# A two-layer transformer trunk on eight cores: attention scores in plain fp32 on row halves, with the mask added by VectorE

## Chip, cores and metric

The kernel runs on all 8 cores of one Trainium2 chip. Its time is the device time of the slowest core, in microseconds (us). No core talks to another: each has 128 of the 1024 tokens as its own, and computes the keys and values of all tokens that these need.

## The reference

Two layers of a decoder trunk, 1024 tokens, model width 1024, 16 heads of 64, all in float32:

```python
# layer 0: forgetting attention, then MLP
q, k, v = split(rmsnorm(h) @ w_qkv, 3)
cum = cumsum(log_sigmoid(rmsnorm(h) @ w_f + b_f))
logits = q @ k.T * 64**-0.5 + (cum[query] - cum[key])
p = softmax(where(key <= query, logits, -1e30))
h = h + (p @ v) @ w_o
h = h + square(relu(rmsnorm(h) @ w1)) @ w2          # 1024 -> 4096 -> 1024
# layer 1: pooling over the last 2, 4, 8, 16 tokens, then MLP
h = h + concat(((trailing_mean - x) @ w_pool) for each group of 256 channels) * pool_scale
h = h + square(relu(rmsnorm(h) @ w1)) @ w2
out = rmsnorm(h) * gain
```

## The kernel before, in words

**Tiling.** A core holds the 1024 tokens up to its last one and computes 144 queries (its 128 tokens and 16 ahead of them for the pooling). Activations lie transposed, channels on partitions. TensorE (PE in the profile) multiplies in a reduced-precision fp32 format at one pass a column; to keep fp32 accuracy each operand is split into a high part, made by ScalarE (ACT), and a low part, made by VectorE (DVE) by subtraction, and each product is three: high x high, low x high, high x low. So is every weight unit of 128 x 1024 (`split_until`, L511 and L802). Weights stream from HBM through a ring of 4 slots of SBUF in the attention and of 16 behind it; SyncE (SP) issues one DMA a unit once the unit 4 (or 16) before it is used up. A few small products are plain fp32 (F32 operands), which the program issues as two instructions each: the sums of squares (L1326), the gate's cumulative sums (L1340, L1341), the softmax sums (L1240), the product of probabilities and values (L1285).

**Attention** goes by 8 pairs of heads. One pair of heads fills the 128 partitions: head 0 on partitions 0 to 63, head 1 on 64 to 127. The order of work on each engine is written out by hand. For pair p TensorE runs (L1346 and after):

- `scores(p)`: for each of 8 key tiles of 128 keys, three products of 128x128 keys with 288 columns of queries. The queries lie in a block-diagonal tile, head 0's 144 in the upper partitions and head 1's 144 in the lower, zeros elsewhere, so one product gives both heads. The last two tiles add the causal mask with a fourth product, identity x mask (L1266). Between the tiles stand the key-projection products of the next pair (`key_step`, 3 of 512 columns a tile, L1206 to L1208). Scores rotate over PSUM banks 0 to 3, one bank a tile.
- `sums(p-1)`: two plain fp32 products of all-ones with the added-up probabilities, one a head, into bank 7.
- `queries(p+1)`, `keys(p+1, 1)`: the rest of the next pair's projections; the second half of the keys goes to bank 3 (`K1_BANK`).
- `weighted_values(p-1)`: 8 key tiles x 2 heads, plain fp32; each head's 64 output rows are half of the array's columns (L1285), into bank 6.
- after pairs 2 and 4 eight `values` tiles of two more pairs; in pair 7 the value products stand where the key products were.

ScalarE turns each score tile into logits (L600, one instruction a head with scale and decay bias, counted by `s_used`), copies keys (L532) and queries (L539, L547), makes high parts, and takes the exponential (L611, two halves a pair). VectorE takes the maximum over key tiles (L933, three steps), adds the low parts of the keys (L823) and queries (L838), subtracts the maximum that GpSimd (POOL) reduced over partitions (L938, two halves), inverts the sums (L910), adds up the probabilities (L952, three steps), scales the output (L918) and takes its low part (L922). In its loop over pairs the order is: maximum(p), output's low part (p-2), weight splits, keys, queries, subtractions(p), keys, inverse(p-1), sums(p), output(p-1).

The gate's cumulative sums give the decay columns `ncol` (L905), once, ahead of the first logits; their product is in bank 7.

**Around it.** In the head, the input arrives in pieces, and TensorE computes the first values tile by tile as the pieces' parts get ready (L1305 to L1311 for the first row of 128 channels, L1317 to L1319 for the others). Behind the attention come the output projection, the MLP (L1291, L1294), the pooling layer (`pool_product`, `pool_windows` L1445 to L1448) and the last MLP (L1493 to L1495 up, L1526 to L1528 down). Between the pool products and windows, and behind the fifth window, TensorE waits for bands and for the MLP's input. `hid1_part` (L1106) makes the low part of the last MLP's hidden values.

Of the kernel before, what the change touches and what calls it, by code (L numbers as in the profile page):

```python
# [30 lines left out]
T = 1024  # L31
# [54 lines left out]

FIRST_LIMIT = 8
# [35 lines left out]
def build(nc, weights, w_vg, x_t, x_own, b_f, gains, pool_scale, key_cols, mask, tri_in, ident_in, band_in, band_halo_in,  # L123
          gain_out, out):
    ctx = ExitStack()
    with ctx:
# [11 lines left out]
        ident_r = at("ident_r", [P, P], F32R, 512)  # L138
        ones = at("ones", [P, P], F32, 1024)
        mask_r = at("mask_r", [P, 2 * Q2], F32R, 1536)  # L140
# [25 lines left out]
        k_hi = at("k_hi", [P, T], F32R, VK + 16 * KB)  # L166
        k_lo = at("k_lo", [P, T], F32R, VK + 20 * KB)
# [8 lines left out]
        mask_f32 = at("mask_f32", [P, 2 * Q2], F32, LP + 33 * KB)  # L176
# [5 lines left out]
        q_hi = [at(f"q_hi{i}", [P, Q2], F32R, HT + 1152 * i) for i in range(2)]  # L182
        q_lo = [at(f"q_lo{i}", [P, Q2], F32R, HT + 2304 + 1152 * i) for i in range(2)]
# [7 lines left out]
        q_f32 = at("q_f32", [P, QN], F32, SC + 9216)  # L191
        diag = at("rstd_diagonals", [P, 2 * P], F32, SC)

# [59 lines left out]
        consts_ready, q_zeroed, e_zeroed = sem("consts_ready"), sem("q_zeroed"), sem("e_zeroed")  # L253
# [8 lines left out]
        scale_done, k_hi_done, k_lo_done = sem("scale_done"), sem("k_hi_done"), sem("k_lo_done")  # L262
        q_half_done, q_step, q_hi_done, q_lo_done = (sem(n) for n in ("q_half_done", "q_step", "q_hi_done", "q_lo_done"))
        s_full, s_used = sem("s_full"), sem("s_used")
# [33 lines left out]
        K1_BANK, COL_BANK = 3, 7  # L298
# [15 lines left out]
        PV_BANKS = [6] * (PAIRS - 1) + [4]  # L314
# [75 lines left out]
        def _(sp):  # L390
            def load_unit(u):
# [12 lines left out]
                else:  # L404
# [6 lines left out]
                    elif b == 3:  # L411

                        sp.wait_ge(s_full, NT * PAIRS)
# [18 lines left out]
            sp.dma_start(mask_f32[:, :], mask).then_inc(mask_s, 16)  # L432
# [25 lines left out]
        def _(gp):  # L458
            gp.memset(ones[:, :], 1.0).then_inc(consts_ready, 1)
            for i in range(2):  # L460
                gp.memset(q_hi[i][:, :].bitcast(F32), 0.0).then_inc(q_zeroed, 1)
                gp.memset(q_lo[i][:, :].bitcast(F32), 0.0).then_inc(q_zeroed, 1)
# [40 lines left out]
        def _(act):  # L503
# [25 lines left out]
            def k_part(p, c):  # L529
                n = PROJ["k", p, c]  # L530
                act.wait_ge(proj_full, n + 1)
                act.activation(k_hi[:, c * HALF:(c + 1) * HALF], bank(proj_bank(n)), ACT.Copy).then_inc(k_hi_done, 1)  # L532
# [7 lines left out]

            def q_high(p):
                act.wait_ge(q_step, 2 * p + 2)
                if p == 0:
                    act.wait_ge(q_zeroed, 4)
                for half in range(2):
                    r = slice(half * HD, (half + 1) * HD)
                    act.activation(q_hi[p % 2][r, half * QN:(half + 1) * QN], q_f32[r, :], ACT.Copy).then_inc(q_hi_done, 1)  # L547
# [22 lines left out]
            act.wait_ge(mask_s, 16)  # L570
            act.wait_ge(ident_s, 16)
            act.activation(mask_r[:, :], mask_f32[:, :], ACT.Copy).then_inc(consts_ready, 1)
            act.activation(ident_r[:, :], ident[:, :], ACT.Copy).then_inc(consts_ready, 1)
# [18 lines left out]
            q_high(0)  # L592
            k_part(0, 1)

            def logits(p, t):
                s = NT * p + t
                act.wait_ge(s_full, s + 1)
                for half in range(2):
                    c0 = (s % 4) * HALF + half * QN
                    act.activation(logit[p % 2][:, t * Q2 + half * QN:t * Q2 + (half + 1) * QN], ps[:, c0:c0 + QN], ACT.Identity,  # L600
# [25 lines left out]
            q_high(1)  # L626
# [11 lines left out]
            q_high(2)  # L638
# [4 lines left out]
            for p in range(2, PAIRS):  # L643
# [5 lines left out]
                if p < PAIRS - 1:  # L649
# [4 lines left out]
                    q_high(p + 1)  # L654
# [139 lines left out]
        def _(dve):  # L794
# [25 lines left out]
            def k_part(p, c):  # L820
                dve.wait_ge(k_hi_done, 2 * p + c + 1)
# [86 lines left out]
            def inverse_sums(p):  # L908
                dve.wait_ge(sum_full, p + 1)
                dve.reciprocal(row_inv[:, :], bank(7, QN)).then_inc(inv_done, 1)  # L910
# [735 lines left out]
```

## Time and profile before

| what | value |
|---|---|
| median of 3 runs | 523.49 us (522.33 to 523.67) |
| the profiled execution | 523.02 us |
| its span, slowest core (6) | 521.2 us |
| spans of the 8 cores | 518.4 to 521.2 us |
| TensorE products busy | 503.0 us, 96% |
| TensorE weight loads busy | 461.0 us, 88% |
| VectorE, ScalarE, GpSimd busy | 360.1, 339.6, 22.7 us |
| chain that ended last, by engine | PE 72%, DVE 17%, DMA 5%, idle issue 2%, ACT 2% |

The span is the time from the first to the last instruction of a core; 1.8 us of the execution lie outside it. Busy times overlap, as the engines run side by side. "PEclk" is the share of 2.4 GHz that TensorE was granted; 0.50 is 1.2 GHz. The durations of TensorE's instructions overlap in its pipeline, so the time that one costs is the distance between the ends of two, not its duration.

### The profile page before, as it was taken

How to read it: one execution, taken by the hardware profiler on the slowest of the kernel's cores; microseconds unless marked ns; L12 is line 12 of the kernel's file. 1: busy time of each engine (PE TensorE's matmuls, PEld its weight loads, DVE VectorE, ACT ScalarE, POOL GpSimd, SP SyncE). 2: the span in 40 equal slices, each digit the busy share in tenths (PEclk: the TensorE clock that was granted, in tenths of full speed). 3: DMA queues.
4: the chain of work that ended last, by engine and by line, in shares of the span. 5: the costliest groups of instructions: out<-in, count | busy, mean ns of one | idle time of the engine just before them, and what ended most of it. 6: DMA issues, size and time to landing. Idle time of an engine off the chain costs nothing.

```text
span 521.2 us, 8548 instructions; the slowest of 8 cores (518.4 to 521.2 us)
## 1 busy us (share of the span) xinstructions
PE 503.0 (96%) x3480; PEld 461.0 (88%) x3480; DVE 360.1 (69%) x486; ACT 339.6 (65%) x578; POOL 22.7 (4%) x33
## 2 busy tenths in 40 slices
PE   4999999999999999999999999999999899999994
PEld 4998888899888998889999999999999788888873
DVE  2965568651377406686388999986787867898783
ACT  5956885533665335855357899875557679897761
POOL 1000001000000000000000310000000000000000
PEclk9989999999999999999999999999999989999999
DMA  8921512110312021131199999889887499999951
GB/s 196 301 55 75 167 40 82 41 41 0 117 47 82 1 82 41 40 122 42 40 289 332 338 329 326 257 247 307 273 266 229 130 289 311 326 334 329 325 175 42
DMA packets 27430, 92.11 MB, mean 177 GB/s; under 512 B 3584, under 2 KB 5120, under 8 KB 27392
## 3 DMA queue, kind: packets, MB, share of 16 engines
q1 hardware_dynamic: 27104, 91.42, 54.8%
q8 instruction: 28, 0.46, 0.4%
q10 hardware_dynamic: 288, 0.16, 0.2%
q14 instruction: 10, 0.08, 0.0%
HBM read 91.04 MB, written 0.52 MB: 176 GB/s over the span
## 4 chain that ended last, share of the span: by engine, by line
PE 72%; DVE 17%; DMA 5%; issue 2%; ACT 2%; SPq 1%; DVEq 0%; ACTq 0%
PE acc L1291 10%; DVE w_lob L802 10%; PE acc L1206 6%; PE acc L1207 6%; PE acc L1208 6%; PE acc L1186 5%; PE acc L1188 4%; PE acc L1187 4%; PE acc L1294 4%; PE acc L1493 3%; DMA w_rawb<-in_weights 3%; PE acc L1495 3%; PE acc L1494 3%; PE acc L1285 2%; PE acc L1225 2%
## 5 line engine op out<-in xcount | busy, mean ns | idle before, releaser
L802 DVE TENSOR_TENSOR w_lob<-w_rawb,w_hib 128x1024 fp32r<-128x1024 f32 x138 | 164.4, 1231 | 22.1 <-ACT w_hib L511 21.6
L511 ACT ACTIVATE w_hib<-w_rawb 128x1024 fp32r<-128x1024 f32 x138 | 138.4, 1049 | 7.2 <-DMA w_rawb<-in_weights 6.9
L1291 PE MATMUL acc<-h_parts,w_hib 128*128 128x288 f32 x256 | 62.9, 336 | 0.8 <-DVE act_sb L1033 0.8
L1291 PE MATMUL acc<-hidden_parts,w_hib 128*128 128x288 f32 x256 | 63.0, 340 | 0.0
L600 ACT ACTIVATE logit<-acc,neg_decay_cols,key_scale 128x144 f32<-128x144 f32 x128 | 51.4, 478 | 10.7 <-PE acc L1263 5.6
L1294 PE MATMUL acc<-hidden_parts,w_lob 128*128 128x144 f32 x256 | 58.0, 232 | 0.0
L1294 PE MATMUL acc<-h_parts,w_lob 128*128 128x144 f32 x256 | 55.0, 235 | 0.6 <-DVE h_parts L1019 0.6
L1186 PE MATMUL acc<-w_hia,x_gain_parts 128*128 128x256 f32 x192 | 54.6, 284 | 0.0
L1188 PE MATMUL acc<-w_loa,x_gain_parts 128*128 128x256 f32 x192 | 54.3, 283 | 0.0
L1187 PE MATMUL acc<-w_hia,x_gain_parts 128*128 128x256 f32 x192 | 54.3, 283 | 0.0
L1206 PE MATMUL acc<-x_gain_parts,w_hia 128*128 128x512 f32 x128 | 50.1, 392 | 0.0
L1207 PE MATMUL acc<-x_gain_parts,w_hia 128*128 128x512 f32 x128 | 50.0, 391 | 0.0
L1208 PE MATMUL acc<-x_gain_parts,w_loa 128*128 128x512 f32 x128 | 50.0, 391 | 0.0
L1294 PEld LDWEIGHTS acc<-hidden_parts,w_lob 128*128 128x128 f32 x256 | 48.4, 191 | 0.2 <-DVE hidden_parts L1024 0.2
L1291 PEld LDWEIGHTS acc<-hidden_parts,w_hib 128*128 128x128 f32 x256 | 47.8, 189 | 0.0
L1294 PEld LDWEIGHTS acc<-h_parts,w_lob 128*128 128x128 f32 x256 | 47.0, 190 | 0.8 <-DVE h_parts L1019 0.8
L1291 PEld LDWEIGHTS acc<-h_parts,w_hib 128*128 128x128 f32 x256 | 46.1, 189 | 1.0 <-issue 1.0
L933 DVE TENSOR_TENSOR max_tmp<-logit 128x1152 f32<-128x1152 f32 x8 | 10.9, 1359 | 49.5 <-ACT logit L600 49.5
L526 ACT ACTIVATE values<-acc,rstd_col 128x256 f32<-128x256 f32 x32 | 14.4, 475 | 44.7 <-PE acc L1188 42.1
L802 DVE TENSOR_TENSOR w_loa<-w_rawa,w_hia 128x1024 fp32r<-128x1024 f32 x21 | 27.5, 1335 | 19.1 <-ACT w_hia L511 19.1
L1186 PEld LDWEIGHTS acc<-w_hia,x_gain_parts 128*128 128x128 f32 x192 | 36.8, 192 | 0.6 <-issue 0.4
L1188 PEld LDWEIGHTS acc<-w_loa,x_gain_parts 128*128 128x128 f32 x192 | 36.8, 192 | 0.0
(204 smaller groups left out, 1091.6 us busy)
## 6 DMA issues: line engine op xcount, KB each, us to landing
w_rawb<-in_weights SPq DMA_DIRECT2D x138, 512.0 KB, 9.4
w_rawa<-in_weights SPq DMA_DIRECT2D x21, 512.0 KB, 3.4
x_stage<-in_x_t SPq DMA_DIRECT2D x7, 512.0 KB, 11.1
w_vg_raw<-in_w_vg SPq DMA_DIRECT2D x7, 136.0 KB, 10.6
residual<-in_x_own SPq DMA_DIRECT2D x1, 576.0 KB, 6.4
w_rawq<-in_weights SPq DMA_DIRECT2D x1, 512.0 KB, 3.7
gain_row<-in_gain_out SPq DMA_DIRECT2D x1, 512.0 KB, 9.8
out<-y_nat SPq DMA_DIRECT2D x2, 256.0 KB, 2.3
```

The source lines that it names most:

```text
L511: act.activation(hi[:, :], raw[:, :], ACT.Copy).then_inc(w_hi, 1)
L600: act.activation(logit[p % 2][:, t * Q2 + half * QN:t * Q2 + (half + 1) * QN], ps[:, c0:c0 + QN], ACT.Identity, bias=ncol[:, t * HEADS + 2 ...
L802: dve.tensor_tensor(lo[:, :], raw[:, :], hi[:, :].bitcast(F32), ALU.subtract).then_inc(w_lo, 1)
L1186: pe.matmul(dst, xg_hi_t(k, t * P, P), hi[:, c], start=(k == 0), stop=False)
L1187: pe.matmul(dst, xg_lo_t(k, t * P, P), hi[:, c], start=False, stop=False)
L1188: mm = pe.matmul(dst, xg_hi_t(k, t * P, P), lo[:, c], start=False, stop=(k == KD - 1))
L1206: pe.matmul(bank(proj_bank(n)), hi[:, w], xg_hi_t(k, c * HALF, HALF), start=(k == 0), stop=False)
L1207: pe.matmul(bank(proj_bank(n)), hi[:, w], xg_lo_t(k, c * HALF, HALF), start=False, stop=False)
L1208: mm = pe.matmul(bank(proj_bank(n)), lo[:, w], xg_hi_t(k, c * HALF, HALF), start=False, stop=(k == KD - 1))
L1291: wide = lambda: pe.matmul(dst[:, 0:Q2], hi[:, w], src[:, k * Q2:(k + 1) * Q2], start=first, stop=last)
L1294: mm = pe.matmul(dst[:, 0:QN], lo[:, w], src[:, k * Q2:k * Q2 + QN], start=False, stop=False)
L1493: pe.matmul(bank(c % 4), x_hi, hi[:, w], start=(k == 0), stop=False)
```

## The change

**Scores.** The keys are kept as one fp32 tile `k_sb` and the queries as one dense fp32 tile of 144 columns (`q_sb`, two buffers), without high and low parts. For each key tile there are two plain fp32 products, one a head: partitions 0 to 63 of keys and queries into one bank, 64 to 127 into the next. Two key tiles fill a pair of banks, and four tiles are issued in a row (a block), followed by four key-projection steps.

**Mask.** The products with the mask go; VectorE adds the mask to the logits of the last two tiles (16 of 144 columns of each head in the first of them, all in the second) ahead of the maximum.

**Banks.** The keys' second half goes to bank 7, the gate sums to bank 3, the softmax sums to the upper half of bank 6 (bank 5 for pair 7). So the first scores wait for `ncol`, the sums of a pair wait for the output of the pair before, and a values product waits for its pair's inverse.

**Order on VectorE.** In the loop the inverse of the sums comes right behind the output's low part, the splits come behind the subtractions.

**Constant products.** TensorE multiplies all-ones with a constant fp32 tile of 512 columns, into banks that nobody reads then: two ahead of the first row, two ahead of the last tile of the first row, one ahead of the first pool window, one behind the fifth.

```diff
+IDLE_FIRST, IDLE_ROW, IDLE_POOL = 2, 2, 1
-        k_hi = at("k_hi", [P, T], F32R, VK + 16 * KB)
-        k_lo = at("k_lo", [P, T], F32R, VK + 20 * KB)
+        k_sb = at("keys", [P, T], F32, VK + 16 * KB)
+        q_sb = [at(f"queries{i}", [P, QN], F32, HT + 576 * i) for i in range(2)]
+        idle_in = at("idle_operand", [P, HALF], F32, SC + 1024)
-        K1_BANK, COL_BANK = 3, 7
+        K1_BANK, COL_BANK = 7, 3
+        PV_BANKS, SUM_BANKS = [6] * (PAIRS - 1) + [4], [6] * (PAIRS - 1) + [5]
+        def score_psum(t, half):
+            return bank(t // 2 % 2 * 2 + half)[:, t % 2 * QN:(t % 2 + 1) * QN]
+        def sum_psum(p):
+            return bank(SUM_BANKS[p])[:, QN:Q2]
...
-                        sp.wait_ge(s_full, NT * PAIRS)
+                        sp.wait_ge(s_full, NT // 2 * PAIRS)
...
+            gp.memset(idle_in[:, :], 1.0).then_inc(idle_ready, 1)
...
@@ ScalarE @@
-            act.activation(mask_r[:, :], mask_f32[:, :], ACT.Copy).then_inc(consts_ready, 1)
-            act.activation(ident_r[:, :], ident[:, :], ACT.Copy).then_inc(consts_ready, 1)
-                    q_high(p + 1)
-                act.wait_ge(s_full, s + 1)
+                act.wait_ge(s_full, NT // 2 * p + t // 2 + 1)
...
@@ VectorE, maximum(p) @@
                 dve.wait_ge(s_used, 2 * NT * (p + 1))
+                dve.wait_ge(mask_s, 16)
+                for t, cols in ((NT - 2, HALO), (NT - 1, QN)):
+                    v, m = (a[:, c * Q2:(c + 1) * Q2].rearrange("p (h n) -> p h n", h=2)[:, :, 0:cols] for a, c in (
+                        (logit[p % 2], t), (mask_sb, t - NT + 2)))
+                    dve.tensor_tensor(v, v, m, ALU.add).then_inc(masked, 1)
...
@@ VectorE, loop over pairs @@
                     attn_part(p - 2)
-                    split_until(U["k", p + 1] + 3)
-                    k_part(p + 1, 0)
+                    inverse_sums(p - 1)
                     q_scaled(p + 1)
-                    q_low(p + 1)
                     shifted(p, 0)
                     shifted(p, 1)
-                    k_part(p + 1, 1)
-                    inverse_sums(p - 1)
+                    split_until(U["k", p + 1] + 3)
                     sums(p)
...
@@ TensorE, sums(p) @@
-                if p:
-                    pe.wait_ge(inv_done, p)
+                if SUM_BANKS[p] in PV_BANKS[:p]:
+                    pe.wait_ge(o_done, p)
+                if p == PAIRS - 1:
+                    pe.wait_ge(v_done, NT * (PAIRS // 2))
...
@@ TensorE, scores(p) @@
+                pe.wait_ge(q_step, 2 * p + 2)
+                if p == 0:
+                    pe.wait_ge(ncol_done, 1)
+                for c in range(2):
+                    pe.wait_ge(k_done, 2 * p + c + 1)
+                    for b in (2 * c, 2 * c + 1):
+                        done = NT // 2 * p + b
+                        if done >= 2:
+                            pe.wait_ge(s_used, 4 * (done - 1))
+                        if p in (3, 5) and b < 2:
+                            pe.wait_ge(v_done, NT * (p // 2) + LATER_V_BANKS.index(2 * b + 1) + 1)
+                        for t in (2 * b, 2 * b + 1):
+                            for half in range(2):
+                                r = slice(half * HD, (half + 1) * HD)
+                                mm = pe.matmul(score_psum(t, half), k_sb[r, t * P:(t + 1) * P], q_sb[p % 2][r, :], start=True, stop=True)
+                        mm.then_inc(s_full, 1)
                     if p < PAIRS - 1:
-                        key_step(p + 1, 0, t)
+                        for k in range(4 * c, 4 * c + 4):
+                            key_step(p + 1, 0, k)
...
@@ TensorE, weighted_values(p) @@
+                if PV_BANKS[p] == SUM_BANKS[p]:
+                    pe.wait_ge(inv_done, p + 1)
...
@@ TensorE, the pauses @@
+            def idle(b, n, src):
+                for _ in range(n):
+                    pe.matmul(bank(b), ones[:, :], src[:, :], start=True, stop=True)
+            idle(3, IDLE_FIRST, idle_in)
...
+                if n == FIRST_PIECES - 1:
+                    first_row(range(c0 // P, c1 // P - 1))
+                    idle(3, IDLE_ROW, idle_in)
+                    first_row([c1 // P - 1])
...
+                if j == 0:
+                    pe.wait_ge(band_s, 16)
+                    idle(7, IDLE_POOL, band)
...
+                if j == WINDOWS_AHEAD:
+                    idle(0, IDLE_POOL, band)
```

## Rows read from the trace of the kernel before

**Rows 1.** Spans of the cores; us from first to last instruction, mean granted clock.

```profile
core 6: 521.2 us, clock 0.991
...
die 0 (median of its cores): 518.7 us, clock 0.992
```

**Rows 2.** Attention by stretch: length; PE, PEld, DVE, ACT, POOL busy; clock; DMA share; GB/s.

```profile
84.66:86.77 2.11, 2.11 (x34) 1.91 (x33) 0.86 (x1) 2.01 (x3) 0.00 (x0) 1.00 0.51 138
86.77:95.97 9.20, 9.20 (x53) 7.85 (x54) 4.30 (x6) 6.93 (x17) 0.00 (x0) 1.00 0.06 25
95.97:106.09 10.12, 10.12 (x77) 8.51 (x77) 9.34 (x13) 4.26 (x9) 1.15 (x1) 1.00 0.27 84
```

**Rows 3.** Timeline of TensorE, scores of pair 1; start us, duration us, engine, line, instruction.

```profile
67.53 0.29 PE L1261 MATMUL acc<-q_hi,k_hi 128*128 128x288 f32 x1
...
74.05 0.29 PE L1261 MATMUL acc<-q_hi,k_hi 128*128 128x288 f32 x1
...
74.45 0.30 PE L1266 MATMUL acc<-mask_r,ident_r 128*128 128x288 f32 x1
...
75.27 0.29 PE L1261 MATMUL acc<-q_hi,k_hi 128*128 128x288 f32 x1
```

**Rows 4.** Timeline of TensorE around the values product of pair 0.

```profile
84.27 0.39 PE L1208 MATMUL acc<-x_gain_parts,w_loa 128*128 128x512 f32 x1
84.59 2.18 PE L1285 MATMUL acc<-logit,values 128*64 128x144 f32 x32
86.70 0.40 PE L1261 MATMUL acc<-q_hi,k_hi 128*128 128x288 f32 x1
```

**Rows 5.** Timeline of TensorE's weight loads, products of one column.

```profile
31.34 1.86 PEld L1326 LDWEIGHTS acc<-ones,x_squares_sum 128*128 128x128 f32 x16 [0.61 <-DVE x_squares_sum L845]
```

**Rows 6.** Timeline of TensorE and VectorE, gate product ahead of the first scores.

```profile
50.68 0.38 PE L1340 MATMUL acc<-gate_a,lower_triangle 128*128 128x128 f32 x2
50.90 0.39 PE L1341 MATMUL acc<-gate_earlier,ones 128*128 128x128 f32 x2
...
51.33 0.29 DVE L905 TENSOR_TENSOR neg_decay_cols<-key_cols,acc 128x128 f32<-128x128 f32 x1 [1.06 <-PE acc L1341]
```

**Rows 7.** Timeline of ScalarE, exponentials of pair 0, logits of pair 1.

```profile
68.22 2.21 ACT L611 ACTIVATE logit<-logit 128x1152 f32<-128x1152 f32 x2
70.33 5.29 ACT L600 ACTIVATE logit<-acc,neg_decay_cols,key_scale 128x144 f32<-128x144 f32 x14
```

**Rows 8.** Timeline of VectorE, pairs 1 and 2.

```profile
87.84 1.05 DVE L910 RECIPROCAL row_inv<-acc 128x144 f32<-128x144 f32 x1
...
96.18 1.36 DVE L933 TENSOR_TENSOR max_tmp<-logit 128x1152 f32<-128x1152 f32 x1 [4.58 <-ACT logit L600]
97.58 1.25 DVE L933 TENSOR_TENSOR max_tmp<-max_tmp 128x576 f32<-128x576 f32 x2
...
98.97 2.84 DVE L802 TENSOR_TENSOR w_loa<-w_rawa,w_hia 128x1024 fp32r<-128x1024 f32 x2
...
104.03 2.63 DVE L938 TENSOR_TENSOR logit<-logit,max_all 128x1152 f32<-128x1152 f32 x2
```

**Rows 9.** Busy time by stretch: head, pooling layer, start of the last MLP.

```profile
34.00:36.00 2.00, 2.00 (x12) 2.00 (x11) 0.90 (x5) 0.78 (x3) 0.00 (x0) 0.51 0.04 8
36.00:38.00 2.00, 2.00 (x10) 1.92 (x10) 0.42 (x2) 0.92 (x4) 0.00 (x0) 0.64 0.00 0
410.00:415.00 5.00, 4.32 (x39) 3.81 (x37) 3.76 (x13) 3.83 (x12) 0.00 (x0) 1.00 0.69 237
415.00:420.00 5.00, 4.12 (x14) 3.27 (x15) 3.20 (x11) 4.01 (x12) 0.00 (x0) 0.66 1.01 233
425.00:430.00 5.00, 5.00 (x26) 4.20 (x25) 4.23 (x7) 4.04 (x7) 0.00 (x0) 1.00 0.77 285
```

**Rows 10.** Timeline of VectorE near the end of the last MLP.

```profile
502.55 4.97 DVE L802 TENSOR_TENSOR w_lob<-w_rawb,w_hib 128x1024 fp32r<-128x1024 f32 x4 [0.29 <-ACT w_hib L511]
507.44 0.69 DVE L1106 TENSOR_TENSOR hidden_parts<-acc,hidden_parts 128x512 fp32r<-128x512 f32 x1
```

More of the change, by code:

```diff
@@ L891, in _ @@
             dve.tensor_tensor(gate_a[:, :], gate_a[:, :], gate_l[:, :], ALU.subtract).then_inc(gate_step, 1)
-            k_part(0, 0)
             split_until(3)
@@ L1157, in bank_free @@
             def bank_free(n):
[L1159 to L1162 removed]
                 if proj_bank(n) < 4:
[L1165 to L1168 removed]
+                    pe.wait_ge(s_used, 2 * NT * (V_PAIR[proj[n][1]] + 1) - 4 * (proj_bank(n) < 2))
                     return
@@ L1244, in scores @@
             def scores(p):
-                pe.wait_ge(q_lo_done, 2 * p + 2)
-                for t in range(NT):
-                    s = NT * p + t
-                    if t % 4 == 0:
-                        pe.wait_ge(k_lo_done, 2 * p + t // 4 + 1)
-                    if s >= 4:
-                        pe.wait_ge(s_used, 2 * (s - 3))
-                    if t == K1_BANK:
-                        pe.wait_ge(k_lo_done, 2 * p + 2)
-                    if p in (3, 5) and t < 4:
-                        pe.wait_ge(v_done, NT * (p // 2) + LATER_V_BANKS.index(t) + 1)
-                    dst, kt = bank(s % 4, Q2), slice(t * P, (t + 1) * P)
-                    masked = t >= NT - 2
-                    pe.matmul(dst, k_hi[:, kt], q_hi[p % 2][:, :], start=True, stop=False)
-                    pe.matmul(dst, k_hi[:, kt], q_lo[p % 2][:, :], start=False, stop=False)
-                    mm = pe.matmul(dst, k_lo[:, kt], q_hi[p % 2][:, :], start=False, stop=not masked)
-                    if masked:
-                        m = t - (NT - 2)
-                        mm = pe.matmul(dst, ident_r[:, :], mask_r[:, m * Q2:(m + 1) * Q2], start=False, stop=True)
-                    mm.then_inc(s_full, 1)
@@ L1295, in token_step, with first_row @@
                 return mm if first else wide()
+            def idle(b, n, src):
+                for _ in range(n):
+                    pe.matmul(bank(b), ones[:, :], src[:, :], start=True, stop=True)
             pe.wait_ge(consts_ready, 1)
+            pe.wait_ge(idle_ready, 1)
+            idle(3, IDLE_FIRST, idle_in)
             for n, (_, c0, c1) in enumerate(X_PIECES[:FIRST_PIECES]):
-                tiles = range(c0 // P, c1 // P)
-                pe.wait_ge(vg_hi_done, 1)
-                pe.wait_ge(xg_hi, n + 1)
-                for t in tiles:
-                    pe.matmul(bank(t, VG), xg_hi_t(0, t * P, P), vg_hi[:, 0:VG], start=True, stop=False)
-                pe.wait_ge(xg_lo, n + 1)
-                for t in tiles:
-                    pe.matmul(bank(t, VG), xg_lo_t(0, t * P, P), vg_hi[:, 0:VG], start=False, stop=False)
-                pe.wait_ge(vg_lo_done, 1)
-                for t in tiles:
-                    pe.matmul(bank(t, VG), xg_hi_t(0, t * P, P), vg_lo[:, 0:VG], start=False, stop=False)
+                def first_row(tiles):
+                    pe.wait_ge(vg_hi_done, 1)
+                    pe.wait_ge(xg_hi, n + 1)
+                    for t in tiles:
+                        pe.matmul(bank(t, VG), xg_hi_t(0, t * P, P), vg_hi[:, 0:VG], start=True, stop=False)
+                    pe.wait_ge(xg_lo, n + 1)
+                    for t in tiles:
+                        pe.matmul(bank(t, VG), xg_lo_t(0, t * P, P), vg_hi[:, 0:VG], start=False, stop=False)
+                    pe.wait_ge(vg_lo_done, 1)
+                    for t in tiles:
+                        pe.matmul(bank(t, VG), xg_hi_t(0, t * P, P), vg_lo[:, 0:VG], start=False, stop=False)
+                if n == FIRST_PIECES - 1:
+                    first_row(range(c0 // P, c1 // P - 1))
+                    idle(3, IDLE_ROW, idle_in)
+                    first_row([c1 // P - 1])
+                else:
+                    first_row(range(c0 // P, c1 // P))
             for k in range(1, KD):
```

84 lines of the change are left out of this document (18 added, 66 removed).

## The prediction

> **What bounds the kernel now.** I read the cores first [rows 1]: the slowest core spans 521.2 us, the undisturbed die 518.7. That execution took 523.02 us, so 1.8 lie around the span; the median of the three runs is 0.5 above it. Then the stretches of one attention pair [rows 2]: TensorE is busy in every microsecond of all three, while VectorE has 14.50 of 21.43 and ScalarE 13.20. The reader is to see that in the attention a microsecond taken off TensorE is a microsecond of the kernel, as long as no cover runs out. Behind the attention the weights' DMA waits for ring slots that TensorE frees, so that stream moves forward with it. The timeline of TensorE shows the pieces [rows 3, 4], and the stretches of the head and the pooling layer show where its clock fell [rows 9].
>
> **Scores, before.** Six key tiles from 67.53 to 74.05 are 1.09 us each, one with a mask product 1.22 [rows 3]. Three key-projection products of 512 columns are in it at 0.227 (a whole unit's 24 make 5.46 us a pair), so three score products of 288 columns take 0.41. A phase of eight tiles is 6 x 1.09 + 2 x 1.22 = 8.98, and 9.20 where it follows the values product [rows 2].
>
> **Scores, after.** Each tile becomes two plain-fp32 products, one on rows 0 to 63 and one on rows 64 to 127, of 144 columns; plain fp32 is issued as two instructions, so 4 a tile, 32 a pair. The nearest row is the values product, plain fp32 on column halves: 32 instructions of 144 columns end 2.11 us after the product ahead of them, and the next full product ends 0.33 later instead of 0.13 [rows 4]. At 2.4 GHz 144 columns are 0.060 us; 32 x 0.060 = 1.92. One such instruction alone would need twice that (two passes: the two instructions of the plain fp32 gate product, 128 columns, end 0.23 after the two before them [rows 6]), so the two column halves run side by side, 0.060 each on the mean. What is left is 0.19 for going into halves and 0.20 for coming back. Row halves are not in this trace. I take the same: a block of four key tiles is 0.19 + 16 x 0.060 + 0.20 = 1.35, two blocks 2.70, with the key products 8.16 a pair. The gain is 1.04 after a values product (pairs 2, 4, 6, 7) and 0.82 otherwise (0, 1, 3, 5): 4.16 + 3.28 = 7.44 us. The two mask products of a pair, 0.13 each, are in it.
>
> From below, going in and out costs nothing: 16 x 0.39 = 6.2 more gain. From above: the halves do not overlap their weight loads. Sixteen plain-fp32 loads of 128 columns took 1.86 us, the last of them 0.19, so 1.67 / 15 = 0.111 each [rows 5]; 32 x 0.111 in place of 32 x 0.060 gives 1.63 more a pair, 13.1 in all, which turns the gain into a loss. I take the value of rows 4, as those products too alternate between two halves of the array, with the same order of two instructions a half. Their loads are 64 columns wide, half as long, so they would fit even one behind the other: that is what the row leaves open.
>
> The Trainium skill, "TensorEngine Tiling (Array Packing)", Key Properties, says against this change that a change of tiling mode drains the engine; the 0.19 and 0.20 of rows 4 agree with it, and by this rule the 32 switches keep the 6.2 us that the lower bound gives back. The same section lets different tiles load weights and multiply in parallel, which would make the sum above the right one; no run so far shows it for rows.
>
> **New waits.** (a) The gate product now sits in a score bank, so TensorE's first score waits for VectorE's decay columns. They start at 51.33 and take 0.29, the product ends at 51.29 [rows 6]: 0.5 us idle once, with nothing else behind it on TensorE to fill it. (b) A bank pair holds two tiles, two pairs to a block, and bank pair n waits for ScalarE's four logits of bank pair n-2. A logit comes every 0.38 us (14 in 5.29 [rows 7]). In pair 1 ScalarE first does the keys' copy and both exponentials of pair 0 and starts its logits 2.8 us after the scores start [rows 3, 7]; bank pair 0 is free at 4.4, 1 at 5.9, where TensorE wants them at 4.1 and then 5.1: 0.3 + 0.8 = 1.1 us. From pair 2 on ScalarE is ready before the scores begin: its eight logits of a block (7 x 0.38 + 0.48 = 3.1 us) fit into one block and four key products (4.08), so nothing.
>
> **VectorE's order** has to be followed, as it decides exponentials, sums and weights. Now maxima, 2.84 of splits, subtractions, then the inverse [rows 8]. After, from the start of a pair's scores: logits done at 8.0 (the second block's first bank pair full at 4.8, then eight logits); mask adds, on 32 and 288 columns, 0.2 + 0.46 (the last maximum step is 288 columns too); maxima 2.6; output's low part 0.2; inverse 1.05; query steps 0.6, whose inputs are there at 11.2; subtractions 2.63 to 15.6; splits 2.8 to 18.3; sums 2.6 and output 0.3 to 21.1. The next scores start at 8.16 + 10.12 = 18.3, their key weights are wanted after the first block at 19.5, the sums at 26.4. So the added mask adds, 0.7 us x 8, and the moved inverse cost nothing; the cover is VectorE's idle time of 6.9 in 21.4 us. The splits, moved behind the subtractions, have 1.1 us of margin where they had about 5. The inverse must now precede the values product, as sums and values share bank 6: done at 12.4, wanted at 16.2. Also gone: the low parts of keys and queries, ScalarE's two query copies and its two constant copies in the head, all beside TensorE. No DMA is added or moved but one: the ring slot on the keys' space is released by a block instead of a tile, earlier by nothing that counts.
>
> **The four pauses.** Each constant product is plain fp32 over 512 columns: two instructions at 144 columns' 0.12 x 3.6 = 0.43 us, 0.85 a product at 2.4 GHz, 1.7 at 1.2. Two of them at the start lie in idle time before 5.6 us, two in the first row before a weight part at 11.9 us that they cannot bring forward. After that the engine is paced by VectorE and the next inputs: 0. The head's fall to 1.2 GHz at 34 to 37.4 us costs the slowest core 0.85 x 2 = 1.7 us (3.4 us at half rate), is absent on die 0, and follows 16 products of one column that stay [rows 1, 5, 9]; I keep it. In the pooling layer TensorE idles 0.7 us and then 0.9, and its clock averages 0.66 in 415 to 420 us: 3.4 us at half rate, 1.4 of it lost with the engine at work [rows 9]. One constant product fits each pause within 0.1 us. If the clock stays at 2.4 GHz, TensorE is 1.4 us earlier. But the end hangs on the stream: VectorE's last hidden part at 507.44 stands behind four splits that follow the DMA [rows 10], and the stream can win back only where it was not full, share 0.77 in 425 to 430 us, 1.15 us at most [rows 9]. I take 0.8; bounds are -0.2 (only the delay) and 1.4.
>
> **Sum.** 7.44 - 0.5 - 1.1 + 0.8 = 6.6 us. Against the profiled 523.02 that is 516.4, against the median 516.9; I say 516.5.
>
> **Rivals.**
> - A, the forecast: 0.64. Its own range, with the cost of a switch between a third and one and a half of 0.39 (+4.1, -3.1) and the pauses' bounds, is 512 to 520.5.
> - B, slower: the weight loads of the row halves go one behind the other. It decides from 0.090 us an instruction on: (7.44 - 0.5 + 0.8) / 256 = 0.030 above the 0.060. At 0.111 each pair takes 8.16 + 1.63 = 9.79, against 9.20 or 8.98: 5.6 lost, 0.5 for (a), no wait (b), 0.8 back: 523.49 + 5.3 = 528.8. For it: rows 5 are the only rows with 128-column plain fp32 loads, and rows 4 would look the same. The Trainium skill, "TensorE: Matmul & The Clock Gate", LDWEIGHTS, says a load lasts by its columns and not its rows, so that half the rows save nothing of it; with loads in order that is this rival. Against it: loads into different halves touch different rows. Chance 0.17.
> - C: the gain is real, but part goes into a wait. The splits come 1.1 us too late and more: key weights of pairs 3, 5 and 7 (the others have a values phase for cover), some 1 us each, or ScalarE's logits hold the last bank pair of each phase by 0.4. 516.5 + 3 to 4 = 520. For it: margins of 1.1 and 1.0 us; against it: both engines idle a third of the time [rows 2]. Chance 0.15.
> - D: overlap only in part, 0.085 to 0.090 an instruction: 523 to 524. Chance 0.04.
>
> **Numbers.** About 0.3% (1.6 us) is what a measurement of this kernel tells from no change. A and C are faster by more, B slower; D is within: faster 0.79, same 0.04, slower 0.17. The range takes in A and C and leaves B and the edges out: 512.5 to 521.5.
>
> **What would show it.** Score instructions end 0.060 apart within a block and blocks last 1.35: A; 0.11 apart: B. The scores phase of pair 4 lasts 8.2. TensorE idle about 0.5 before the first score and about 1 in pair 1, none later; an idle at the first key product after a block, released by VectorE's split, means C. Clock 1.00 between 410 and 425 us, and an idle before the last hidden part near the end shows how much of that was taken by the stream. Wrong would be a phase above 9.0 us, or an attention as long as before.

## The result, and the profile after

The changed kernel took 515.59 us (median of 4 runs, 515.01 to 516.25), the kernel before, beside it on the same chip, 522.98 (4 runs, 522.33 to 523.67). The ratio is 0.9859 with a 95% interval of 0.984 to 0.9879. The profiled execution took 516.25 us; that of before 523.02. Every median in this document leaves out executions in which a whole die ran at a lower clock.

The spans of the cores, which answer to [rows 1]:

```profile
core 3: 514.5 us, clock 0.994
...
die 0 (median of its cores): 513.9 us, clock 0.994
```

The same three stretches of a pair of heads as in [rows 2], core 3 of the changed kernel:

```profile
84.80:86.91 2.11, 2.11 (x34) 1.91 (x33) 2.04 (x3) 0.60 (x1) 0.00 (x0) 1.00 0.48 138
86.91:95.20 8.29, 8.29 (x58) 6.42 (x56) 0.81 (x4) 6.36 (x18) 0.00 (x0) 1.00 0.08 30
95.20:105.32 10.12, 10.12 (x77) 8.51 (x77) 9.98 (x13) 5.36 (x7) 1.15 (x1) 1.00 0.27 83
```

The values product and the stretch of sums, queries and keys have kept their 2.11 and 10.12 us. Only the scores' phase is shorter, 8.29 in place of 9.20, and TensorE is busy through all of it.

The timeline of TensorE where the scores of pair 4 begin (before it, [rows 4] show the same place of an earlier pair):

```profile
144.84 2.18 PE L1245 MATMUL acc<-logit,values 128*64 128x144 f32 x32
146.95 1.25 PE L1223 MATMUL acc<-queries,keys 64*128 64x144 f32 x16
148.13 0.50 PE L1166 MATMUL acc<-x_gain_parts,w_hia 128*128 128x512 f32 x1
148.47 0.39 PE L1167 MATMUL acc<-x_gain_parts,w_hia 128*128 128x512 f32 x1
...
150.76 0.39 PE L1168 MATMUL acc<-x_gain_parts,w_loa 128*128 128x512 f32 x1
151.08 1.25 PE L1223 MATMUL acc<-queries,keys 64*128 64x144 f32 x16
152.26 0.50 PE L1166 MATMUL acc<-x_gain_parts,w_hia 128*128 128x512 f32 x1
152.60 0.40 PE L1167 MATMUL acc<-x_gain_parts,w_hia 128*128 128x512 f32 x1
```

Read the starts. Full products follow each other at 0.23. The block starts 0.32 after the last one (0.09 more), lasts 1.18 to the next full product, and the one after that starts 0.34 later (0.11 more). So a block costs the key stream 1.38 us.

The waits of TensorE, whole span, core 3: line, releaser, sum in us, times, longest:

```profile
PE acc L1261 <- POOL idle_operand L465: 1.5, 1, 1.5
...
PE acc L1223 <- ACT logit L588: 0.8, 2, 0.6
...
PE acc L1223 <- issue: 0.4, 1, 0.4
```

The first stands at the very start of the kernel. The timeline of TensorE, with the first scores, where the third of these falls, and pair 1, where the second does; below it VectorE's decay columns:

```profile
50.87 0.39 PE L1315 MATMUL acc<-gate_earlier,ones 128*128 128x128 f32 x2
51.69 1.25 PE L1223 MATMUL acc<-queries,keys 64*128 64x144 f32 x16 [0.43 <-issue]
...
67.40 1.25 PE L1223 MATMUL acc<-queries,keys 64*128 64x144 f32 x16
...
71.80 0.76 PE L1223 MATMUL acc<-queries,keys 64*128 64x144 f32 x8 [0.17 <-ACT logit L588]
73.16 0.76 PE L1223 MATMUL acc<-queries,keys 64*128 64x144 f32 x8 [0.60 <-ACT logit L588]
```

```profile
51.30 0.29 DVE L876 TENSOR_TENSOR neg_decay_cols<-key_cols,acc 128x128 f32<-128x128 f32 x1 [1.82 <-PE acc L1315]
```

VectorE in pair 2, in its new order (against [rows 8]); the scores of this pair started at 86.91:

```profile
98.26 1.05 DVE L880 RECIPROCAL row_inv<-acc 128x144 f32<-128x144 f32 x1
...
99.74 2.62 DVE L914 TENSOR_TENSOR logit<-logit,max_all 128x1152 f32<-128x1152 f32 x2
102.28 2.35 DVE L787 TENSOR_TENSOR w_loa<-w_rawa,w_hia 128x1024 fp32r<-128x1024 f32 x2
```

Last, the stretches of [rows 9], core 3:

```profile
34.00:36.00 2.00, 2.00 (x11) 2.00 (x11) 0.88 (x5) 0.33 (x1) 0.00 (x0) 0.50 0.00 0
36.00:38.00 2.00, 2.00 (x12) 1.92 (x12) 0.40 (x2) 1.35 (x5) 0.00 (x0) 0.78 0.00 0
410.00:415.00 5.00, 5.00 (x27) 3.69 (x26) 3.66 (x13) 4.29 (x13) 0.00 (x0) 1.00 0.99 193
415.00:420.00 5.00, 5.00 (x28) 4.25 (x27) 3.47 (x7) 3.11 (x6) 0.00 (x0) 1.00 0.97 331
425.00:430.00 5.00, 5.00 (x24) 4.09 (x23) 5.00 (x6) 5.00 (x6) 0.00 (x0) 1.00 1.00 330
```

The clock's column is the third from the right. Its fall in the head is still there; the one behind the pooling layer is gone.

**Where the time went.** Four marks on TensorE's timeline cut the span: the first score instruction, the end of the last values product, the first product of the first hidden part of the last MLP, and TensorE's end. The slowest core of each profile (6 before, 3 after):

| | before | after | change |
|---|---|---|---|
| first score at | 51.04 | 51.69 | +0.65 |
| attention from there | 209.79 | 204.43 | -5.36 |
| to the first hidden part | 155.92 | 155.94 | +0.02 |
| last MLP on TensorE | 97.17 | 95.27 | -1.90 |

The four changes add up to -6.59. The two slowest cores differ by little in the head, as both show the fall of the clock there.

### The profile page after: what moved, and what is told of

Its sections match the earlier page's. It is cut to its first block, busy times and chain, and to the rows that moved or that the text cites. A ratio compares the mean times of both kernels' runs of the same rounds, so it can differ in the third digit from the quotient of the medians.

```text
span 514.5 us, 8633 instructions; the slowest of 8 cores (511.6 to 514.5 us)
## 1 busy us (share of the span) xinstructions
PE 501.4 (97%) x3540; PEld 450.7 (88%) x3540; DVE 346.7 (67%) x470; ACT 331.7 (64%) x560; POOL 21.1 (4%) x30
## 4 chain that ended last, share of the span: by engine, by line
PE 76%; DVE 16%; ACT 3%; issue 2%; DMA 2%; SPq 0%; DVEq 0%; ACTq 0%
PE acc L1251 10%; DVE w_lob L787 9%; PE acc L1166 6%; PE acc L1167 6%; PE acc L1168 5%; PE acc L1146 5%; PE acc L1147 4%; PE acc L1148 4%; PE acc L1254 4%; PE acc L1223 3%; PE acc L1466 3%; PE acc L1501 3%; PE acc L1499 3%; PE acc L1468 3%; PE acc L1500 3%; PE acc L1467 3%
## 5 line engine op out<-in xcount | busy, mean ns | idle before, releaser
L588 ACT ACTIVATE logit<-acc,neg_decay_cols,key_scale 128x144 f32<-128x144 f32 x128 | 48.1, 485 | 17.0 <-PE acc L1223 16.9
L1166 PE MATMUL acc<-x_gain_parts,w_hia 128*128 128x512 f32 x128 | 51.6, 403 | 0.0
L1167 PE MATMUL acc<-x_gain_parts,w_hia 128*128 128x512 f32 x128 | 50.1, 391 | 0.0
L787 DVE TENSOR_TENSOR w_loa<-w_rawa,w_hia 128x1024 fp32r<-128x1024 f32 x21 | 25.0, 1220 | 30.4 <-ACT w_hia L514 30.4
L902 DVE TENSOR_TENSOR logit<-logit,mask 128x32 f32<-128x32 f32 (+1 forms) x16 | 4.5, 322 | 58.6 <-ACT logit L588 58.6
## 6 DMA issues: line engine op xcount, KB each, us to landing
gain_row<-in_gain_out SPq DMA_DIRECT2D x1, 512.0 KB, 11.4
```

The lines of the kernel that those rows point to most:

```text
L787: dve.tensor_tensor(lo[:, :], raw[:, :], hi[:, :].bitcast(F32), ALU.subtract).then_inc(w_lo, 1)
L1166: pe.matmul(bank(proj_bank(n)), hi[:, w], xg_hi_t(k, c * HALF, HALF), start=(k == 0), stop=False)
L1167: pe.matmul(bank(proj_bank(n)), hi[:, w], xg_lo_t(k, c * HALF, HALF), start=False, stop=False)
```

## The experiments

Each run is told by its ratio to the kernel before on its own chip; the changed kernel's is 0.9859. All edits but that of experiment 3 are made to the changed kernel. "Attention" is the second line of the table; it repeats within 0.1 us from core to core unless said otherwise.

**1. No matmuls on constants.**

```
IDLE_FIRST, IDLE_ROW, IDLE_POOL = 0, 0, 0
```

> The changed kernel with all four pauses left without the short matmuls on constants. Theory (the two pauses ahead of the pooling keep the clock at full, the two of the head do nothing for the end): the stretch from the first pooling window to the last matmul grows by 1.5 us, the granted clock falls to about 0.8 between 408 and 422 us again, and the time is 515.6 + 1.5 = 517.1 us. Rival (the last stage got shorter through the DMA stream, which started earlier against it): no change of that stretch, 515.6. Second rival (the head's matmuls matter too): more than 2 us slower, with a later first score instruction.

Median 517.65, ratio 0.9891 (0.9871 to 0.9912); the interval overlaps that of the changed kernel, so the trace has to decide. The last MLP took 96.69 to 96.87 us on four cores, whose clock averaged 0.66 to 0.69 in 410 to 415 us, and 95.25 to 95.29 on three whose clock stayed; attention kept 204.43. One more core took 96.34 with a clock of 1.00: there TensorE started three blocks of down products late, each right behind VectorE's hidden part, which had stood behind a split of weights. Core 3 in the stretch that has 1.00 in the changed kernel:

```profile
410.00:415.00 5.00, 5.00 (x17) 4.04 (x18) 2.20 (x9) 2.96 (x9) 0.00 (x0) 0.66 0.78 311
```

So the fall costs 1.5 us where it comes, and the theory holds for the cores on which it comes, with a new fact: without the constant products it comes on some cores and not on others. The first score started at 48.8 to 51.2 us over the eight cores, in the changed kernel at 48.8 to 51.7.

**2. Constants in the pooling layer alone.**

```
IDLE_FIRST, IDLE_ROW, IDLE_POOL = 0, 0, 1
```

> The changed kernel with the matmuls on constants kept in the two pauses of the pooling alone. Theory: the same time as the changed kernel within 0.3 us (515.6), the first score instruction starts as early as with the head's matmuls. Rival (the head's matmuls save a part of the slow stretch of the head, 0.5 to 1.7 us): 516.1 to 517.3, and the granted clock between 33 and 37 us falls on more cores than the two that show it in the changed kernel.

Median 516.23, ratio 0.9869 (0.9852 to 0.9886), not told apart from the changed kernel. The head's clock fell on one core, the first score started at 49.0 to 50.9 us, and the last MLP took 95.25 to 95.30 on all eight. The pooling pair does the work; nothing shows a use of the head pair.

**3. The kernel before with the two pooling constants.**

```
+ if j == 0:
+     pe.wait_ge(band_s, 16)
+     idle(7)
...
+ if j == WINDOWS_AHEAD:
+     idle(0)
```

> The kernel before with nothing added but the two matmuls on the window band, one ahead of the first pooling window and one ahead of the first product of the last hidden part. Theory (the clock is the whole of it and adds to the rest): 1.5 us faster than the kernel before (521.5 against 523.0), with a granted clock of 1.00 between 410 and 430 us. Rival (in the kernel before, the last stage hangs on its weight stream, so the clock gives back 0.8 or less): 522.2 or more.

Median 520.86, ratio 0.9961 (0.9948 to 0.9974), 2.0 us less than before. The last MLP took 95.25 to 95.31 on all eight cores, where before had 96.73 to 97.24. The rival falls: the stream of weights takes back none of the clock's 1.5. But the slowest core of before, at 97.17, had lost some 0.4 more than cores 0 to 3 (96.8), and that was no matter of the clock. Core 6 of before, TensorE:

```profile
507.68 0.39 PE L1528 MATMUL acc<-w_lob,hidden_parts 128*128 128x512 f32 x1
508.18 0.50 PE L1526 MATMUL acc<-w_hib,hidden_parts 128*128 128x512 f32 x1
```

The second starts 0.50 behind the first in place of 0.23, right as the hidden part of [rows 10] ends at 508.13, and the ends fall back by 0.37 against core 0. The same wait stands on one core of the changed kernel, core 1, whose last MLP took 95.97 with a clock of 1.00:

```profile
500.07 0.68 DVE L1073 TENSOR_TENSOR hidden_parts<-acc,hidden_parts 128x512 fp32r<-128x512 f32 x1
500.81 0.50 PE L1499 MATMUL acc<-w_hib,hidden_parts 128*128 128x512 f32 x1 [0.40 <-DVE hidden_parts L1073]
```

**4. Both heads on the same row half.**

```
- r = slice(half * HD, (half + 1) * HD)
+ r = slice(0, HD)
```

> The changed kernel with both heads' scores taken from rows 0 to 63 of keys and queries, so that neighbouring matmuls share their rows of the array; the scores of the second head of each pair are left out, and those of the first are computed twice. Theory (side by side on two row halves, the load of one half lies under the matmul of the other): 256 score instructions of 0.060 us become 0.111 us or longer, 13 us slower at the least (528.7), 0.8 us more for each block of 16. Rival (a matmul on 64 rows costs its 144 columns alone, whichever half it is on): no change, 515.6.

The scores of the second head of each pair are left out, those of the first computed twice. Median 529.85, ratio 1.0138 (1.0115 to 1.0162). The timeline of core 0 in pair 2:

```profile
86.95 2.22 PE L1223 MATMUL acc<-queries,keys 64*128 64x144 f32 x16
89.10 0.50 PE L1166 MATMUL acc<-x_gain_parts,w_hia 128*128 128x512 f32 x1
```

A block lasts 2.15 in place of 1.18: 0.97 / 16 = 0.061 more for each instruction, 0.122 in all. Attention is 218.92 us, 14.49 longer; 16 blocks at 0.97 are 15.5, and the waits of pair 1 (1.10 with what hangs on them) are gone here. Next to each other on different row halves two such products take the time of one. What sets the 0.122 this run can't tell: by [rows 6] one such instruction alone takes some 0.12, and a load as in [rows 5] takes 0.111. The 0.061 of the changed kernel is under both, so there the loads of the two halves overlap as well as the products. The price is near that of rival B; its condition, loads one behind the other, was not met.

**5. Blocks of two tiles.**

```
- for k in range(4 * c, 4 * c + 4):      (behind both b)
+ for k in range(2 * b, 2 * b + 2):      (behind each b)
      key_step(p + 1, 0, k)
```

> The changed kernel with two key tiles to a block and two key steps behind each: 32 blocks of 8 score instructions in place of 16 of 16, the same work otherwise. Theory (a block costs 0.9 us of streaming per 16 instructions plus 0.42 us for going to the half-height form and back): each of the 16 added round trips costs 0.42 us, so 6.7 us slower than the changed kernel (522.3), less up to 1.1 us if the waits of pair 1 go with the smaller blocks. Rival (the gain over the kernel before is the cheaper scores, and the blocks are incidental): within 0.5 us of the changed kernel.

Median 520.93, ratio 0.997 (0.9955 to 0.9985). Timeline of core 3 in pair 4:

```profile
148.64 0.40 PE L1168 MATMUL acc<-x_gain_parts,w_loa 128*128 128x512 f32 x1
148.96 0.76 PE L1223 MATMUL acc<-queries,keys 64*128 64x144 f32 x8
149.65 0.50 PE L1166 MATMUL acc<-x_gain_parts,w_hia 128*128 128x512 f32 x1
149.99 0.40 PE L1167 MATMUL acc<-x_gain_parts,w_hia 128*128 128x512 f32 x1
```

A block of 8 costs 0.09 + 0.69 + 0.11 = 0.89, a block of 16 costs 1.38. Twice 0.89 less 1.38 leaves 0.40 for one trip into halves and back, and 0.061 for an instruction. Attention is 209.9 us, as long as before the change (209.79). The waits of pair 1 are gone here, so the 16 added trips cost 5.5 + 1.1 = 6.6 us, 0.41 each. With 32 trips the cheaper score products win nothing in the attention; its gain hangs on having 16. (In pair 7 the value products are divided between the blocks in the same way.)

**6. VectorE's old order.**

```
  attn_part(p - 2)
- inverse_sums(p - 1)
+ split_until(U["k", p + 1] + 3)
  q_scaled(p + 1)
  shifted(p, 0)
  shifted(p, 1)
- split_until(U["k", p + 1] + 3)
+ inverse_sums(p - 1)
  sums(p)
```

> The changed kernel with VectorE's old order: the weight parts ahead of the subtractions, the inverse behind them. Theory (the order hides under TensorE's queue either way): the same time, 515.6 within 0.3 us, and attention still 204.4 us long. Rival (with TensorE 5.4 us shorter the exponentials come in late): the values products wait up to 1 us in each pair, up to 6 us slower.

Median 528.63, ratio 1.0121 (1.0097 to 1.0144): 13 us slower than the changed kernel, and slower than before it. The theory was wrong. Attention took 215.07 us on core 0, 216.7 to 216.8 on six cores and 218.2 on core 5. Core 5, around the values product of pair 2, VectorE and then TensorE:

```profile
141.44 2.84 DVE L787 TENSOR_TENSOR w_loa<-w_rawa,w_hia 128x1024 fp32r<-128x1024 f32 x2
...
144.76 2.62 DVE L914 TENSOR_TENSOR logit<-logit,max_all 128x1152 f32<-128x1152 f32 x2
147.30 1.05 DVE L880 RECIPROCAL row_inv<-acc 128x144 f32<-128x144 f32 x1
```

```profile
148.45 3.71 PE L1245 MATMUL acc<-logit,values 128*64 128x144 f32 x32 [1.99 <-issue]
152.09 1.34 PE L1223 MATMUL acc<-queries,keys 64*128 64x144 f32 x16
```

The inverse ends at 148.35 and the values product starts 0.10 later. Both read or write bank 6, where the change had put the sums. In five pairs the product waited some 2 us. Here the clock then fell (0.56 between 148.5 and 152 us), so that it took 3.64 us in place of 2.11; behind the same wait in pairs 3 to 5 it took 2.11. Core 0 had no such fall: its 10.6 us over the changed kernel are what the waits cost. The other cores had one fall each, core 5 two, and each fall added some 1.7.

**7. The inverse ahead, the splits in their old place.**

```
  inverse_sums(p - 1)
+ split_until(U["k", p + 1] + 3)
  q_scaled(p + 1)
  shifted(p, 0)
  shifted(p, 1)
- split_until(U["k", p + 1] + 3)
```

> The changed kernel with the inverse where the change put it and the weight parts back ahead of the subtractions. The run with the whole old order was 13 us slower, with TensorE waiting 2.06 us ahead of each values product for the inverse. Theory (only the inverse's place matters, since the sums share the bank that the values product writes): 515.6 within 0.5 us. Rival (the weight parts ahead of the subtractions make the exponentials late by 2.4 us, and that is what the values product waits for): most of the 13 us stays.

Median 514.78, ratio 0.9848 (0.9824 to 0.9873); attention 204.4 us, on one core 204.9. The inverse's place is all of the 13 us, the waits and the falls of the clock behind them; the splits' place is nothing.

**8. The decay columns waited for later.**

```
- if p == 0:
-     pe.wait_ge(ncol_done, 1)
...
+ if done == 1:
+     pe.wait_ge(ncol_done, 1)
```

> The changed kernel with the wait for the decay columns moved from the first score instruction to the second pair of banks of pair 0 (the first that writes the bank they are read from). Theory: of the 0.43 us of idle time before the first score instruction, 0.2 to 0.43 goes, 515.3; too little for the timing to show surely, so it is read from the trace as a shorter stretch from the last gate product to the first queries product (9.02 us before it). Rival (ScalarE's logits, which need the same columns, then stall the next block instead): no change of that stretch.

Median 515.16, ratio 0.9855 (0.9833 to 0.9877): the timing can't tell. The trace can, core 3:

```profile
50.49 0.39 PE L1315 MATMUL acc<-gate_earlier,ones 128*128 128x128 f32 x2
50.80 1.25 PE L1223 MATMUL acc<-queries,keys 64*128 64x144 f32 x16
```

0.31 from the gate product to the score in place of 0.82. Six cores keep an attention of 204.4, so those have the 0.51 us. On two it is 204.8 and 204.9: TensorE waited 1.1 to 1.2 us for the logits of pair 1 in place of 0.8. One core of experiment 7 shows the same 1.2 without this edit, so I don't put it down to the edit.

**9. ScalarE reads pair 1 first.**

```
+ for t in range(4):
+     logits(1, t)
  probs(0, 0)
  probs(0, 1)
- for t in range(NT):
+ for t in range(4, NT):
      logits(1, t)
```

> The changed kernel with ScalarE reading the first four key tiles of pair 1 ahead of the exponentials of pair 0. Theory (TensorE's two waits of 0.17 and 0.60 us in pair 1, with the two mode switches between the halves of a split block, come from ScalarE's order): the scores of pair 1 take 8.3 in place of 9.39 us, 1.1 us less, 514.5. Rival (the exponentials, 3 us later, make the sums of pair 0 late, so the wait moves to the sums product): a wait of up to 1 us ahead of the sums, no gain.

Median 514.60, ratio 0.9846 (0.9825 to 0.9868); attention 203.7 us, 0.73 less. Both waits of pair 1 went, and 0.26 came back at the sums product, which now waited for the later exponentials:

```profile
73.31 0.47 PE L1202 MATMUL acc<-sum_tmp,ones 128*64 128x144 f32 x4 [0.26 <-DVE sum_tmp L928]
```

Theory and rival each hold in part.

**10. Sums behind the values product.**

```
  scores(p)
- if p: sums(p - 1)
  queries(p + 1)
  keys(p + 1, 1)
  weighted_values(p - 1)
+ sums(p - 1)
```

So for pairs 0 to 5. On VectorE the inverse moves from ahead of the query steps to right behind `sums(p)`, and the values products up to pair 5 no longer wait for it.

> The changed kernel with the sums product of pairs 0 to 5 moved from the end of the scores to right behind the values product of the same pair, which also writes half the array's columns, and the inverse directly ahead of its use. Theory (each sums product costs 0.48 us where it stands, 0.24 of it the change of form and back; behind the values product it needs no change): 0.24 x 6 = 1.4 us faster than the changed kernel (514.2), and attention 203.0 us long on every core. Rival (VectorE's sums of the next pair wait 1 to 2.5 us for the late product to free their buffer, and the exponentials, maximum and splits behind them with it): a new wait of TensorE of 1 us or more in some pair, no gain.

Median 513.54, ratio 0.9814 (0.979 to 0.9838); attention 202.36 us on all cores, 2.07 less. That is 0.35 a pair, not 0.24: 0.59 goes where the product stood (its 0.40, its entry, and the slow start of the query products behind it), and 0.25 comes behind the values product. VectorE did wait for it, by up to 2.4 us, but nothing on TensorE waited for VectorE:

```profile
84.17 1.36 DVE L928 TENSOR_TENSOR sum_tmp<-logit 128x1152 f32<-128x1152 f32 x1 [2.42 <-PE acc L1202]
```

**11. The statistics products made wide.**

```
- mm = pe.matmul(bank(V0_ORDER[0])[:, SS + n:SS + n + 1], sq_sum[...], ones[:, 0:1], ...)
+ mm = pe.matmul(bank(V0_ORDER[0])[:, SS + n:SS + n + P], sq_sum[...], ones[:, :], ...)
```

> The changed kernel with each of the 16 one-column products of the token statistics made 128 columns wide; each next one overwrites all but the first column of the one before, and each takes no longer, 0.11 us, since the weight load sets it. Theory (the clock's fall at 34 us, seen on 1 to 4 of 8 cores in each profile, follows from the 1.9 us in which TensorE multiplies single columns): no core shows a granted clock under 0.95 between 33 and 38 us, the latest first score instruction starts at 50.2 in place of 51.7, up to 1.5 us faster. Rival (the fall has another cause, such as the slow start of a core): 1 to 4 cores show it again, 515.6.

Median 514.72, ratio 0.9839 (0.9817 to 0.9862). The 16 took 1.95 us as before, and no core showed the fall. But the profiles of experiments 6 and 7 showed none either, with the narrow products. The interval overlaps the changed kernel's. Undecided: around 34 us the fall comes on 0 to 3 of 8 cores from profile to profile, and its cause stays open. The spans of this run are close together, 511.6 to 513.0 us on 40 cores; but one execution of experiment 12, with the same wide products, has two cores at a mean clock of 0.994 and 1 to 2 us longer than its others.

**12. All together.** Experiments 8 to 11 and the pooling constants alone.

> The changed kernel with the later wait for the decay columns, ScalarE's first four tiles of pair 1 ahead of the exponentials of pair 0, the sums products of pairs 0 to 5 behind the values products, the 128-column products of the token statistics, and no matmuls on constants in the head. Theory (each of these took its own wait or change of form away, and they add): attention from the first score instruction 204.43 - 2.08 (sums) - 1.10 (pair 1; its sums product, for which the run with ScalarE's order alone waited 0.26, stands elsewhere now) = 201.25 us, the first score instruction 0.5 us earlier, in all 515.6 - 3.7 = 511.9, and 510.5 if no core shows the fall of the clock in the head. Rival (VectorE, whose sums now wait for the products, and the exponentials that come 3 us later in pair 0 collide in pairs 0 and 1): a wait of 0.5 us or more ahead of a values product there, attention 201.8 us or longer.

Median 511.25, ratio 0.9789 (0.977 to 0.9808), the fastest of all: 2.1% under the kernel before. Attention was 201.30 us on every core against 201.25 expected, the first score started at 48.5 to 49.2 us, and no core showed the fall of the clock in the head. TensorE waited for nothing in the attention; sums and next scores now stand behind the values product (core 0):

```profile
80.45 2.18 PE L1245 MATMUL acc<-logit,values 128*64 128x144 f32 x32
82.47 0.41 PE L1202 MATMUL acc<-sum_tmp,ones 128*64 128x144 f32 x4
82.81 1.25 PE L1223 MATMUL acc<-queries,keys 64*128 64x144 f32 x16
```

The rival's collision did not come.

## Why the prediction was right, and where it was not

The forecast was 516.5 us, rival A; 515.59 was measured, inside A's own range. The direction and the size came from the right mechanism, but two terms were off by about 1 us each, and one made up for the other.

- **Row halves run side by side.** Taken from the column halves of [rows 4]: 0.060 an instruction. Measured 0.061. Experiment 4 shows neighbours on one half at 0.122 against the 0.111 of [rows 5]: rival B had its price nearly right and its condition wrong. Rows 5 are not the only plain fp32 products with loads of 128 columns, against what the prediction says: those of [rows 6] have them too, at 0.23 for two, and could have told no more. The two rules that the prediction took from the Trainium skill, "TensorEngine Tiling (Array Packing)", Key Properties, hold in these runs: different halves load and multiply in parallel (0.061 against 0.122), and the change of mode costs (0.40 a trip against the 0.39 of rows 4). A load of 64 rows and 128 columns is as long in the profile as one of 128 rows (0.19 us), as rival B had it.
- **A block lasts 1.35.** Measured 1.38 in the key stream.
- **7.44 us from the scores' phases.** This term was too large. Over the pairs the phase became shorter by 0.84, 0.77 (waits taken out), 0.91, 0.77, 0.91, 0.77, 0.91 and 0.89: 6.77 us. The key products behind a block start up to 0.24 apart, not 0.2275, and pairs 1, 3 and 5 pay some 0.08 each for the entry into halves ahead of the phase as well. With 1.10 of waits in pair 1, attention gained 5.36 where the prediction's 7.44 and 1.1 make 6.34, so the piece was 1.0 us too large.
- **(a) 0.5 of idle at the first score.** It was 0.51, by experiment 8.
- **(b) 1.1 in pair 1, none later.** The sum came out, its parts did not: the waits were 0.17 and 0.60, not 0.3 and 0.8, and the rest of the 1.10 (9.39 against 8.29) is a trip or slower start behind each, which the prediction had left out. Experiment 9 took them away, so ScalarE's order is shown as the cause.
- **VectorE's order.** The timings were right: the inverse was done 12.4 us after the scores began (99.31 - 86.91), and wanted at 16.3. That the splits' move costs nothing is shown by experiment 7. My view ahead of experiment 6 that the whole order was indifferent was wrong: the prediction had said itself that sums and values share bank 6, and the margin is 3.9 us, and the old order puts the inverse 5.9 us further back (it starts 11.4 us after the scores of its phase in the changed kernel, 17.2 in experiment 6), which makes the wait of 2.
- **Head constants 0, head's fall kept.** Right by experiments 1 and 2; that the fall has to do with the one-column products is not shown.
- **Pooling constants 0.8 net.** This step failed. The loss of the fall was 1.5 us and all of it came back. The step had said that the end hangs on the stream and takes 0.6 back, since VectorE's last splits follow the DMA. Yet on six cores of before the last MLP took 96.7 to 96.9 and with the clock kept 95.3, and in experiment 3, with nothing else changed, 95.3 as well. The wait that the step had in mind is real, but small, and comes on some cores in some executions, with the clock's fall and without: some 0.4 on cores 6 and 7 of before (97.17 and 97.24), 0.7 on core 1 of the changed kernel. It hit the slowest core before and not the slowest core after, so that one gained 1.9. Why it comes where it does is open.
- **Rivals C and D.** No wait for splits or late logits appeared from pair 2 on, and no partial overlap.

The sum, predicted 6.6, measured 6.59 between the slowest cores of the two profiles: 1.0 too much in the attention and 1.1 too little in the last MLP. Its exactness is luck, also in which core was the slowest. Between the medians the gain is 7.4; the head's fall, which hit the slowest core of both profiles, does not hit every execution.

## What to carry to other kernels

A product on half the array is worth as much as the number of times that the engine goes into halves and back: price the trip (0.40 us here) against what an instruction saves, and put all products of the same form behind each other, the small ones too; moving six small sums products behind the values products won 2.1 us, more than a quarter of what the whole change did. When two results come to share a bank, the reader of the first stands ahead of the writer of the second; look where that reader is in its engine's order before anything else. To tell whether a stream or TensorE sets the end, read TensorE's waits and not the idle time of the engine that feeds it, and read them on every core: one core can have a wait that its neighbours lack.

## What the hardware showed that I had not expected

- The clock's falls are not the same on all cores. Without the constant products, the pause of 0.88 us behind the pooling windows was followed by 3.4 us at the lower level (1.2 GHz) on all eight cores of before, but on four of eight in experiment 1. With one constant product of some 1.0 us in each pause (at 407.74 and 411.01 on core 3 of the changed kernel) none of the twelve profiles showed it on any core.
- Behind waits of 2 us inside the attention the clock fell now and then: 8 times in the 40 such waits of experiment 6's profile, on seven of eight cores (0.56 in 148.5 to 152 us on core 5). Each fall cost some 1.7 us on top of the wait (216.77 us of attention with one, 215.07 with none).
- Full products behind a block of half-array products start 0.34 and then 0.23 to 0.24 us apart for some time, while ScalarE reads the scores. I did not separate the two.
